# The merge of the first mixer's two branches: 64 fp32 products become 192 products of high and low parts

## Chip, cores, metric

The kernel runs on one core of one Trainium2 chip. The metric is the device time of one execution in microseconds (us), as the median of several runs. Five engines work side by side and meet only at semaphores: TensorE (PE; the loads of its stationary operand are shown as PEld), VectorE (DVE), ScalarE (ACT), GpSimd (POOL) and SyncE (SP), which here only issues loads of weights.

## What is computed

Two transformer blocks, one after the other, over 256 tokens of width 1024. The first block is a feed-forward layer, a mixer, and another feed-forward layer. The change is in the mixer's last part:

```python
o_a = o_a * jax.nn.silu(gog...)                    # gated linear attention, normed and gated
y_a = o_a.reshape(B, S, GLA_V_W) @ w_br_gla        # 256x512 @ 512x1024
y_b = o_b....reshape(B, S, MOBA_W) @ w_br_moba     # block attention, 256x512 @ 512x1024
merged = jax.nn.sigmoid(ga) * y_a + jax.nn.sigmoid(gb) * y_b
return merged @ w_out                              # 256x1024 @ 1024x1024
```

`ga` and `gb` are the last 2048 columns of the mixer's input projection (16 gate tiles of 128 columns).

## The kernel before

**Split products.** Almost every matrix product with a large weight is made of three: an activation `x` is held as `x_hi + x_lo` and a weight as `whi + wlo` (type fp32r), and `whi x_hi + whi x_lo + wlo x_hi` is summed in PSUM. One item of weights is 128x1024 (512 KB). Its way: SyncE loads it into one of 6 places of `raw`; ScalarE copies it rounded into one of 4 places of `whi` ("high half", L2139); VectorE subtracts that from `raw` into `wlo` ("low half", L1331); TensorE multiplies. A place of `raw` is free for the next load when its low half is done, a place of `whi`/`wlo` when TensorE has finished with it (`tile`).

**One stream.** `weight_stream` lists all items in the order of use. Each engine walks it with its own `Cursor`: `take()` moves to the next item and splits ahead up to `LOOK` = 2 items, so where a split stands on ScalarE and VectorE follows from where `take()` is called there. Between the weights stand items `ada`: slices of the modulation weights, which VectorE multiplies and sums into a row (`scalar_tensor_tensor`, L1343) and frees at once.

**Order around the change** (`block1_mix`, on each engine). TensorE does the 16 gate tiles, 24 products each. Between them a `tick` runs a piece of the two attentions, written as generators: their last pieces are the transposes of `o_a` (`gla_oT`) and the products that give `o_b` (`moba_o`). ScalarE copies both from PSUM into `oaT` and `obT` (L2344, L2365). On VectorE the head sums of the norm of `o_a` (L1610 to L1612), a power on GpSimd (L2723) and two multiplies (L1618, L1620) come before the transposes. Behind that power GpSimd issues a load of 2 MB (`mem_b<-memory`). Ahead of the last gate tile TensorE sums the row of modulation (L488), for which all 8 `ada` steps must be done.

Then the merge, 8 blocks of 128 columns, in pairs that share two items. TensorE makes both branch products of a block in fp32 right from `raw` (L859; no split: items of kind `raw`, which hold their places until a whole pair is done). VectorE multiplies with the two gates (L1728, which waits once for the sigmoid of all gates on ScalarE, L2395), adds the two (L1731); ScalarE copies the sum rounded into `mhi` (L2403); VectorE subtracts into `mlo` (L1735). The output projection `w_out` follows: 8 items, 12 products of 512 columns each (L563 to L565), four items for each half of the columns.

Of the kernel before, what the change touches and what calls it, by code (L numbers as in the profile page):

```python
# [33 lines left out]
class Book:  # L34
# [20 lines left out]
    def up(self, name, *key):  # L55
        return self.step(name, key, 1)
# [12 lines left out]
class Cursor:  # L69


    def __init__(self, stream):
        self.stream, self.next_item, self.split, self.held = stream, 0, 0, set()
        self.held = {j for j, item in enumerate(stream) if item[0] == "raw"}

    def blocked(self):
        return any(j <= self.split - NRAW for j in self.held)

    def upto(self, last):
        first = self.split  # L80
        while self.split <= last and not self.blocked():
            self.split += 1
        return range(first, self.split)
# [20 lines left out]
    def done(self, j):  # L104
        return j < self.split

    def drop(self, j):
        self.held.discard(j)

# [51 lines left out]
def weight_stream():  # L161

    ff1 = ffn_stream("ff1_gu", "ff1_dn")
    mods = [("mod", "w_mod", c, k) for k in range(8) for c in range(2)]
    stream = ff1[:1] + mods[:2] + ff1[1:2] + mods[2:4] + ff1[2:3] + mods[4:]
    stream += weave(ff1[3:-4], ada(2) + late(3, 4, 6, 7)) + ff1[-4:] + weights("xa_wk", 2)
    w1 = (weights("w_in_s", 4) + weights("w_in_m", 4) + weights("w_in_s", 8, a=4)
          + weights("w_in_m", 4, a=8) + weights("w_in_m", 4, a=4) + weights("w_in_s", 16, a=12))  # L170
    stream += w1[:32] + weave(w1[32:], ada(5))
    for n in range(4):
        stream += weights("w_br_gla", 1, "raw", n) + weights("w_br_moba", 1, "raw", n)
    stream += weights("w_out", 8) + weights("xa_wk", 2, a=6)
# [95 lines left out]
def program(nc, D, out, stack, book):  # L270
# [23 lines left out]

    mem_a, mem_b = inside("mem_a", 24160, 4096), inside("mem_b", 20832, 4096)
    Ft = sb("Ft", [128, FSIZE])
    ids = sb("ids", [128, 256], U32)
# [53 lines left out]
    gates2 = mem(X + 14752, 4096).rearrange("p (c n i) -> p c n i", c=2, n=8)  # L351
    oaT, obT = mem(X + 5120, 1024), mem(X, 1024)
    mpr, mrg = mem(X + 3072, 1024), mem(X + 4096, 512)
    restmp = {"ff1": mem(X + 2816, 2048), "mix": mem(X + 2816, 2048), "ff2": mem(X + 2816, 2048)}
# [57 lines left out]
    nth = {j: i for i, j in split_at.items()}  # L412
    raws = [j for j in range(items) if stream[j][0] == "raw"]
    ada_at = {stream[j][2:]: j for j in range(items) if stream[j][0] == "ada"}
# [42 lines left out]
    def tensor_engine():  # L457
# [244 lines left out]
        def gla():  # L702
# [78 lines left out]
            for q in range(2):  # L781
                o = bank(("gla_oT", q))
                if q == 0:
                    t.wait_ge(*at("gla_v", "out"))
                for k in range(2):
                    for r in range(2):
                        c = r * 512 + (2 * q + k) * 128
                        ins = t.transpose(o[:, k * 256 + r * 128:k * 256 + r * 128 + 128], oa[:, c:c + 128],
                                          ident)
                ins.then_inc(*up("gla_t", "oT", q))  # L790
                give(("gla_oT", q), "gla_a", "oT", q)

        def moba():
# [20 lines left out]
            for q in range(2):  # L814
# [10 lines left out]
                ins.then_inc(*up("moba_t", "o", q))  # L825
                give(("moba_o", q), "moba_a", "o", q)

        def block1_mix():
# [18 lines left out]
            for n in range(8):  # L847
                if n % 2 == 0:
                    ja, jm = cur.take()[0], cur.take()[0]
                    t.wait_ge(*at(f"raw{ja % NRAW}", ja))  # L850
                    t.wait_ge(*at(f"raw{jm % NRAW}", jm))
                o = bank(("merge", n))
                if n == 0:
                    t.wait_ge(*at("gla_a", "oT", 1))
                    t.wait_ge(*at("moba_a", "o", 1))
# [5 lines left out]
                ins.then_inc(*up("br", n))  # L861
                if n % 2:
                    cur.drop(ja)
                    cur.drop(jm)
                give(("merge", n), "merge", n, "prod")
# [454 lines left out]
    def vector_engine():  # L1320
# [305 lines left out]
        def gla():  # L1626
# [50 lines left out]
            yield  # L1677
            yield

        def moba():  # L1680
# [18 lines left out]
            yield  # L1699
            yield  # L1700

        def block1_mix():
# [16 lines left out]
            for n in range(8):  # L1719
                if n % 2 == 0:  # L1720
                    ja, jm = take(), take()
                x, y = (n % 2) * 512, (n % 2) * 256
                v.wait_ge(*at("br", n))
                if n == 0:
                    v.wait_ge(*at("half"))
                if n > 1:
# [9 lines left out]
                                ALU.subtract).then_inc(*up("mlo", n))  # L1736
                if n % 2:
                    cur.drop(ja)
                    cur.drop(jm)
            ada_poll()  # L1740
# [387 lines left out]
    def scalar_engine():  # L2128
# [182 lines left out]
        def gla():  # L2311
# [30 lines left out]
            for q in range(2):  # L2342
                a.wait_ge(*at("gla_t", "oT", q))
                a.activation(oaT[:, q * 512:(q + 1) * 512], spot["gla_oT", q], ACT.Copy).then_inc(*up("gla_a", "oT", q))  # L2344

        def moba():
# [16 lines left out]
            for q in range(2):  # L2363
                a.wait_ge(*at("moba_t", "o", q))
                a.activation(obT[:, q * 512:(q + 1) * 512], spot["moba_o", q], ACT.Copy).then_inc(*up("moba_a", "o", q))  # L2365

        def block1_mix():
# [30 lines left out]
            for n in range(8):  # L2398
                if n % 2 == 0:
                    ja, jm = take(), take()  # L2400
                c, y = slice(n * 256, (n + 1) * 256), (n % 2) * 256
                a.wait_ge(*at("merge", n, "sum"))
                a.activation(m[0][:, c], mrg[:, y:y + 256], ACT.Copy).then_inc(*up("mhi", n))  # L2403
                if n % 2:
                    cur.drop(ja)
                    cur.drop(jm)
            for _ in range(8):
# [422 lines left out]
    def sync_engine():  # L2830
        s = nc.sync
        for j, (kind, name, *i) in enumerate(stream):
            if j >= NRAW:
# [3 lines left out]
                elif stream[k][0] == "mod" and stream[k][2] == 0 and stream[k][3] < NMOD:  # L2837
                    s.wait_ge(*at("ada_t", "shift", stream[k][3]))
                elif stream[k][0] in SUMS:
                    s.wait_ge(*at("ada", k))  # L2840
                else:
                    s.wait_ge(*at("br", 2 * (raws.index(k) // 2) + 1))
            src = D[name][GATES.index(i[0]), i[1]] if kind == "ada" else D[name][MODS.index(i[0]), i[1]] if kind == "mod" else D[name][i[0]]
# [162 lines left out]
```

## Time and profile before

| what | value |
|---|---|
| timed runs, median of 3 | 1647.37 us (1646.9 to 1648.84) |
| the profiled execution, its own time | 1645.41 us |
| its span, first to last instruction | 1644.1 us |
| mean granted clock of TensorE | 0.982 |
| busy: TensorE, VectorE, ScalarE, GpSimd | 91%, 64%, 44%, 21% of the span |
| the 128 records of the fp32 branch products (L859) | 27.8 us busy |

An fp32 product stands in the trace as two records, an fp32r product as one. Matmul records overlap, so the distance from start to start is the price of one, not its duration. On VectorE and ScalarE the next instruction starts a little ahead of the end of the one before, where it need not wait for it.

### The profile page before, as it was taken

What the parts mean: (1) busy time and instruction counts of PE and PEld (TensorE: products, weight loads), DVE (VectorE), ACT (ScalarE), POOL (GpSimd) and SP (SyncE); (2) the same over time, 40 slices, a digit from 0 to 9 for tenths busy, and PEclk for the clock granted to TensorE, in tenths of its full rate; (3) what the DMA queues carried; (4) which work ended last, traced back from release to release, by engine and by line L of the source; (5) the groups of instructions that cost most, each with busy time, mean ns of one, the idle gap of its engine ahead of it and who ended that gap; (6) DMA issues with size and microseconds to landing.
All of it is one profiled execution on the core that took longest, in us unless ns stands there. A gap on an engine that the chain in (4) does not pass through costs nothing.

```text
span 1644.1 us, 21501 instructions
## 1 busy us (share of the span) xinstructions
PE 1498.3 (91%) x7908; PEld 1105.2 (67%) x7908; DVE 1057.2 (64%) x1962; ACT 722.9 (44%) x1581; POOL 337.0 (21%) x326
## 2 busy tenths in 40 slices
PE   6999999999999999898999989988988888888776
PEld 6899998889899998888996665544433343333222
DVE  5687774656666656658653275667677677676654
ACT  4445455454354344654241143444444444444443
POOL 0200010000010000100001033434354444444441
PEclk9999999999999999899999999999999999999999
DMA  8988884437667656333342479999999999999995
GB/s 330 384 285 309 297 302 134 150 119 273 214 189 239 213 183 224 119 120 95 99 141 106 176 285 341 399 421 421 421 421 421 421 421 422 421 421 422 421 422 246
DMA packets 91738, 470.48 MB, mean 286 GB/s; under 512 B 10864, under 2 KB 11024, under 8 KB 58096
## 3 DMA queue, kind: packets, MB, share of 16 engines
q0 software_dynamic: 40096, 284.39, 42.5%
q1 hardware_dynamic: 50688, 183.52, 32.5%
q8 instruction: 63, 1.03, 0.3%
q10 hardware_dynamic: 848, 1.18, 0.2%
q14 instruction: 43, 0.35, 0.1%
HBM read 462.51 MB, written 4.46 MB: 284 GB/s over the span
## 4 chain that ended last, share of the span: by engine, by line
PE 58%; DMA 25%; DVE 8%; ACT 6%; issue 2%; POOL 1%; SPq 0%; ACTq 0%; DVEq 0%; POOLq 0%
DMA Ft<-peer_uv,ids 20%; PE ps L1303 8%; PE ps L519 7%; PE ps L520 7%; PE ps L521 7%; PE ps L1123 3%; DVE Ft L2115 2%; PE ps L644 2%; PE ps L645 2%; PE ps L646 2%; DMA uhi<-peer_uv,ids 2%; PE ps L563 2%; PE ps L1206 2%; PE ps L565 2%; PE ps L564 2%
## 5 line engine op out<-in xcount | busy, mean ns | idle before, releaser
L1303 PE MATMUL ps<-Ft 128*128 128x512 f32 x792 | 387.8, 625 | 80.6 <-ACT Ft L2683 79.6
L1303 PEld LDWEIGHTS ps<-Ft 128*128 128x128 f32 x792 | 145.7, 196 | 300.5 <-ACT Ft L2683 167.8
L2115 DVE CUSTOM_DVE_ANT_0 Ft<-Ft 128x1024 f32<-128x1024 f32 x198 | 242.6, 1225 | 147.4 <-DMA Ft<-peer_uv,ids 138.1
L1331 DVE TENSOR_TENSOR wlo<-raw,whi 128x1024 fp32r<-128x1024 f32 x228 | 275.8, 1233 | 87.0 <-ACT whi L2139 86.1
L519 PE MATMUL ps<-uhi,whi 128*128 128x256 f32 x1088 | 314.0, 289 | 9.1 <-DVE wlo L1331 6.0
L520 PE MATMUL ps<-ulo,whi 128*128 128x256 f32 x1088 | 309.7, 285 | 0.0
L521 PE MATMUL ps<-uhi,wlo 128*128 128x256 f32 x1088 | 309.5, 284 | 0.0
L2816 POOL DMA_INDIRECT Ft<-peer_uv,ids x198 | 218.7, 1104 | 302.3 <-PE ps L1303 273.6
L2139 ACT ACTIVATE whi<-raw 128x1024 fp32r<-128x1024 f32 x228 | 232.4, 1050 | 35.0 <-DMA raw<-ff_gu 11.2
L519 PEld LDWEIGHTS ps<-uhi,whi 128*128 128x128 f32 x1088 | 210.4, 193 | 13.8 <-issue 6.9
L520 PEld LDWEIGHTS ps<-ulo,whi 128*128 128x128 f32 x1088 | 210.6, 194 | 2.0 <-issue 0.7
L521 PEld LDWEIGHTS ps<-uhi,wlo 128*128 128x128 f32 x1088 | 210.4, 193 | 0.0
L2677 ACT ACTIVATE Ft<-Ft 128x1 f32<-128x1 f32 x256 | 51.7, 202 | 346.3 <-DVE Ft L2115 345.8
L2683 ACT ACTIVATE Ft<-Ft 128x128 f32<-128x128 f32 x256 | 102.7, 401 | 8.4
L2260 ACT ACTIVATE Ft<-ps 128x256 f32<-128x256 f32 x44 | 16.9, 383 | 159.3 <-PE ps L521 159.3
L2680 ACT ACTIVATE Ft<-Ft 128x1 f32<-128x1 f32 x256 | 75.4, 294 | 8.3
L644 PE MATMUL ps<-whi,mhi 128*128 128x512 f32 x176 | 70.0, 398 | 1.0 <-DVE wlo L1331 1.0
L645 PE MATMUL ps<-wlo,mhi 128*128 128x512 f32 x176 | 69.4, 394 | 0.0
L1546 DVE TENSOR_TENSOR Ft<-ps,Ft 128x256 f32<-128x256 f32 x44 | 18.7, 424 | 78.9 <-ACT Ft L2260 78.9
L646 PE MATMUL ps<-whi,mlo 128*128 128x512 f32 x176 | 69.0, 392 | 0.0
L2745 POOL TENSOR_TENSOR Ft<-Ft 128x512 f32<-128x512 f32 x6 | 8.6, 1453 | 282.3 <-DVE Ft L1468 282.3
L1303 PE MATMUL ps<-mlo,Ft 128*128 128x512 f32 x116 | 56.8, 612 | 10.2 <-ACT Ft L2683 10.1
(453 smaller groups left out, 2257.7 us busy)
## 6 DMA issues: line engine op xcount, KB each, us to landing
raw<-ff_gu SPq DMA_DIRECT2D x88, 512.0 KB, 5.0
raw<-w_mod SPq DMA_DIRECT2D x48, 512.0 KB, 5.6
raw<-ff_dn SPq DMA_DIRECT2D x44, 512.0 KB, 5.2
raw<-w_in SPq DMA_DIRECT2D x32, 512.0 KB, 3.7
raw<-w_in_s SPq DMA_DIRECT2D x28, 512.0 KB, 3.6
raw<-w_ada SPq DMA_DIRECT2D x24, 512.0 KB, 6.0
raw<-w_out SPq DMA_DIRECT2D x14, 512.0 KB, 3.9
raw<-w_in_m SPq DMA_DIRECT2D x12, 512.0 KB, 3.7
```

Source lines behind the costliest of these rows:

```text
L519: t.matmul(o, hi[:, c], x[0][:, i], start=(k == 0), stop=False)
L520: t.matmul(o, hi[:, c], x[1][:, i], start=False, stop=False)
L521: return t.matmul(o, lo[:, c], x[0][:, i], start=False, stop=(k == 7))
L644: t.matmul(acc[n, r], m[0][:, c], a, start=(f == 0), stop=False)
L645: t.matmul(acc[n, r], m[0][:, c], b, start=False, stop=False)
L646: return t.matmul(acc[n, r], m[1][:, c], a, start=False, stop=(f == 21))
L1303: ins = t.matmul(acc[r][c], diag[n % NDIAG], gbuf[SEAT[n]][:, 1024 + c * 512:1024 + (c + 1) * 512], start=False, stop=(n % 128 == 127))
L1331: v.tensor_tensor(lo, raw_slot(j), hi.bitcast(F32), ALU.subtract).then_inc(*up("lo", j))
L2115: v.tensor_tensor_reduce(pjunk, gbuf[SEAT[n]][:, 0:1024], xn[:, q // 8, :], 1.0, 0.0, ALU.mult, ALU.add, dots[:, n:n + 1]).then_inc(*up("d ...
L2139: a.activation(split_slot(j)[0], raw_slot(j), ACT.Copy).then_inc(*up("hi", j))
L2683: a.activation(diag[n % NDIAG], ident, ACT.Copy, scale=wgt[:, c]).then_inc(*up("diag", n))
L2816: p.indirect_dma_start(gbuf[SEAT[n]], None, D["peer_uv"], bass.IndirectOffsetOnAxis(ap=ids[:, n:n + 1], axis=0)).then_inc(*land(f"gather{S ...
```

## The change

The branch weights become ordinary items of the stream: ScalarE and VectorE split them, and TensorE makes three fp32r products for each fp32 one, so 192 for 64. The two activations are split as well: ScalarE's copies now write the high parts (`oa_hi`, `ob_hi`), and VectorE makes the low parts from PSUM (`rest_of`, 4 subtractions of 128x512). With that the items that held their places in `raw` are gone, and the two PSUM tiles are given free by VectorE and no longer by ScalarE.

```diff
-    def blocked(self):
-        return any(j <= self.split - NRAW for j in self.held)
...
-        stream += weights("w_br_gla", 1, "raw", n) + weights("w_br_moba", 1, "raw", n)
+        stream += weights("w_br_gla", 1, a=n) + weights("w_br_moba", 1, a=n)
...
@@ tensor_engine, block1_mix
-                    t.wait_ge(*at(f"raw{ja % NRAW}", ja))
-                    t.wait_ge(*at(f"raw{jm % NRAW}", jm))
+                    t.wait_ge(*at("lo", jm))
...
-                for src, j, c in ((oaT, ja, 0), (obT, jm, 256)):
+                for (lo, hi), j, c in ((oaT, ja, 0), (obT, jm, 256)):
+                    whole, rest = split_slot(j)
                     for k in range(4):
-                        a = (n % 2) * 512 + k * 128
-                        ins = t.matmul(o[:, c:c + 256], raw_slot(j)[:, a:a + 128],
-                                       src[:, k * 256:(k + 1) * 256], start=(k == 0), stop=(k == 3))
+                        a = slice((n % 2) * 512 + k * 128, (n % 2) * 512 + k * 128 + 128)
+                        i = slice(k * 256, (k + 1) * 256)
+                        t.matmul(o[:, c:c + 256], whole[:, a], hi[:, i], start=(k == 0), stop=False)
+                        t.matmul(o[:, c:c + 256], whole[:, a], lo[:, i], start=False, stop=False)
+                        ins = t.matmul(o[:, c:c + 256], rest[:, a], hi[:, i], start=False, stop=(k == 3))
...
@@ vector_engine, at the end of gla() and of moba()
+            for q in range(2):
+                rest_of(oaT, "gla", spot["gla_oT", q], q, "oT")
+
+        def rest_of(x, name, o, q, key):
+            c = slice(q * 512, (q + 1) * 512)
+            v.wait_ge(*at(name + "_a", key, q))
+            v.tensor_tensor(x[0][:, c], o, x[1][:, c].bitcast(F32), ALU.subtract).then_inc(*up(name + "_v", key, q))
...
+            for q in range(2):
+                rest_of(obT, "moba", spot["moba_o", q], q, "o")
...
@@ scalar_engine, the copies of gla() and of moba()
-                a.activation(oaT[:, q * 512:(q + 1) * 512], spot["gla_oT", q], ACT.Copy).then_inc(*up("gla_a", "oT", q))
+                a.activation(oaT[1][:, q * 512:(q + 1) * 512], spot["gla_oT", q], ACT.Copy).then_inc(*up("gla_a", "oT", q))
```

How the instructions stand on ScalarE around the merge, as a difference from before to after: L2395 is the sigmoid of the gates, L2139 a high half of a weight, L2403 the rounded copy of a block's sum.

```order
 L2395 ACT_TABLE_LOAD
 L2395 ACTIVATE Ft<-Ft 128x2x1024 x2
-L2403 ACTIVATE mhi<-Ft 128x256 x6
+L2139 ACTIVATE whi<-raw 128x1024 x2
+L2403 ACTIVATE mhi<-Ft 128x256 x2
+L2139 ACTIVATE whi<-raw 128x1024 x2
+L2403 ACTIVATE mhi<-Ft 128x256 x2
+L2139 ACTIVATE whi<-raw 128x1024 x2
+L2403 ACTIVATE mhi<-Ft 128x256 x2
 L2139 ACTIVATE whi<-raw 128x1024 x2
 L2403 ACTIVATE mhi<-Ft 128x256 x2
```

The high halves of the second pair of branch weights now stand between the sigmoid and the first copy, and those of the third and fourth pair behind the copies of the pair before.

VectorE at the same place, after the change: L1373 is the row of modulation (L1379 before), L1325 a low half (L1331 before), L1731, L1734 and L1738 the merge product, the sum and the low part of a block (L1728, L1731 and L1735 before).

```order
L1373 TENSOR_TENSOR Ft<-ps,Ft 128x1024 [waits bg5,ada_t]
L1325 TENSOR_TENSOR wlo<-raw,whi 128x1024 [waits hi] x3
L1731 TENSOR_TENSOR Ft<-ps,Ft 128x512 [waits half,br]
L1734 TENSOR_TENSOR Ft<-Ft 128x256 [waits merge]
L1738 TENSOR_TENSOR mlo<-Ft,mhi 128x256 [waits mhi]
L1731 TENSOR_TENSOR Ft<-ps,Ft 128x512 [waits tile]
L1734 TENSOR_TENSOR Ft<-Ft 128x256 [waits merge]
L1738 TENSOR_TENSOR mlo<-Ft,mhi 128x256 [waits mhi]
L1325 TENSOR_TENSOR wlo<-raw,whi 128x1024 [waits hi] x2
L1731 TENSOR_TENSOR Ft<-ps,Ft 128x512 [waits mlo,br]
```

Before, the first merge product stood right behind the row of modulation, and no low half stood between the blocks until the last pair; now three stand ahead of the first, and two ahead of each later pair.

VectorE in the gate stage, after the change: L1679 is the new subtraction, L1604 to L1606 the head sums (L1610 to L1612 before), L1612 and L1614 the two multiplies (L1618 and L1620 before).

```order
L1325 TENSOR_TENSOR wlo<-raw,whi 128x1024 [waits hi]
L1679 TENSOR_TENSOR ob_lo<-ps,ob_hi 128x512 [waits moba_a] x2
L1604 TENSOR_TENSOR Ft<-Ft 128x1024 [waits gla_a]
L1605 TENSOR_REDUCE Ft<-Ft 128x8 [waits hn]
L1606 TENSOR_SCALAR Ft<-Ft 128x8 [waits hn]
L1325 TENSOR_TENSOR wlo<-raw,whi 128x1024 [waits hi]
L1612 TENSOR_TENSOR Ft<-Ft 128x1024 [waits hnp,gla_v]
L1614 TENSOR_TENSOR Ft<-Ft 128x1024 [waits hn]
```

The two subtractions for `obT` stand ahead of the head sums and wait for ScalarE's two copies; those for `oaT` stand some ten rows further down, between two gate weights.

## Rows read from the trace of the kernel before

**Rows 1.** The page's first part: busy time, share of span, instructions.
```profile
PE 1498.3 (91%) x7908; PEld 1105.2 (67%) x7908; DVE 1057.2 (64%) x1962; ACT 722.9 (44%) x1581; POOL 337.0 (21%) x326
```
**Rows 2.** Chain of waits, 340 to 480 us: start, length, what.
```profile
396.39 1.72 PE ps L488 x4
...
400.98 27.63 PE ps L859 x128
```
**Rows 3.** Timeline of TensorE: start, length, instruction; a gate tile, output projection.
```profile
378.88 0.36 PE L519 MATMUL ps<-uhi,whi 128*128 128x256 f32 x1
...
399.85 0.28 PE L520 MATMUL ps<-ulo,whi 128*128 128x256 f32 x1
...
399.97 0.28 PE L521 MATMUL ps<-uhi,wlo 128*128 128x256 f32 x1
...
428.25 0.58 PE L563 MATMUL ps<-whi,mhi 128*128 128x512 f32 x1
...
439.37 0.39 PE L563 MATMUL ps<-whi,mhi 128*128 128x512 f32 x1
```
**Rows 4.** Timeline, the merge's start; in brackets idle time ahead and its releaser.
```profile
401.01 0.38 ACT L2148 ACTIVATE Ft<-ps 128x256 f32<-128x256 f32 x1 [4.20 <-PE ps L521]
...
402.71 3.71 ACT L2395 ACTIVATE Ft<-Ft 128x2048 f32<-128x2048 f32 x2
406.52 0.69 DVE L1728 TENSOR_TENSOR Ft<-ps,Ft 128x512 f32<-128x512 f32 x1 [7.15 <-ACT Ft L2395]
...
408.56 0.68 DVE L1728 TENSOR_TENSOR Ft<-ps,Ft 128x512 f32<-128x512 f32 x1
```
**Rows 5.** Timeline, blocks 5 and 6 with two splits between them.
```profile
421.74 0.69 DVE L1728 TENSOR_TENSOR Ft<-ps,Ft 128x512 f32<-128x512 f32 x1 [1.39 <-PE ps L859]
...
422.92 0.42 ACT L2403 ACTIVATE mhi<-Ft 128x256 fp32r<-128x256 f32 x1 [3.03 <-DVE Ft L1731]
423.24 1.99 ACT L2139 ACTIVATE whi<-raw 128x1024 fp32r<-128x1024 f32 x2
...
424.31 2.36 DVE L1331 TENSOR_TENSOR wlo<-raw,whi 128x1024 fp32r<-128x1024 f32 x2 [0.52 <-ACT whi L2139]
426.59 0.69 DVE L1728 TENSOR_TENSOR Ft<-ps,Ft 128x512 f32<-128x512 f32 x1
```
**Rows 6.** Timeline of VectorE, ScalarE and GpSimd in the gate stage.
```profile
366.83 1.22 DVE L1610 TENSOR_TENSOR Ft<-Ft 128x1024 f32<-128x1024 f32 x1
...
369.60 1.66 POOL L2723 TENSOR_TENSOR Ft<-Ft 128x8 f32<-128x8 f32 x1 [124.68 <-DVE Ft L1612]
...
369.66 0.60 ACT L2365 ACTIVATE Ft<-ps 128x512 f32<-128x512 f32 x1 [0.74 <-PE ps L824]
...
372.38 1.22 DVE L1618 TENSOR_TENSOR Ft<-Ft 128x1024 f32<-128x1024 f32 x1
...
375.43 1.22 DVE L1331 TENSOR_TENSOR wlo<-raw,whi 128x1024 fp32r<-128x1024 f32 x1
...
377.77 1.22 DVE L1331 TENSOR_TENSOR wlo<-raw,whi 128x1024 fp32r<-128x1024 f32 x1
...
391.56 1.06 ACT L2139 ACTIVATE whi<-raw 128x1024 fp32r<-128x1024 f32 x1 [0.50 <-DMA raw<-w_in_s]
...
393.80 1.28 DVE L1343 SCALAR_TENSOR_TENSOR Ft<-raw,Ft 128x1024 f32<-128x1024 f32 x1
```
**Rows 7.** Groups of instructions by line, shapes apart: busy, mean ns, idle before.
```profile
L1728 DVE TENSOR_TENSOR Ft<-ps,Ft 128x512 f32<-128x512 f32 x8 | 5.5, 690 | 12.1 <-ACT Ft L2395 7.1 <-PE ps L859 4.9
```
**Rows 8.** Windows: length, busy by engine, PEclk, DMA share, GB/s.
```profile
374.00:398.00 24.00, 24.00 (x193) 23.04 (x192) 18.29 (x16) 10.41 (x16) 0.00 (x0) 1.00 1.00 397
347.76:351.17 3.41, 3.20 (x15) 3.23 (x16) 2.53 (x6) 2.64 (x4) 0.00 (x0) 0.50 0.59 159
```
**Rows 9.** Timeline of TensorE, a tile that waited for its low half.
```profile
347.97 0.55 PE L519 MATMUL ps<-uhi,whi 128*128 128x256 f32 x1 [2.48 <-DVE wlo L1331]
```

More of the change, by code:

```diff
@@ L72, in __init__ @@
     def __init__(self, stream):
-        self.stream, self.next_item, self.split, self.held = stream, 0, 0, set()
-        self.held = {j for j, item in enumerate(stream) if item[0] == "raw"}
-    def blocked(self):
-        return any(j <= self.split - NRAW for j in self.held)
+        self.stream, self.next_item, self.split = stream, 0, 0
     def upto(self, last):
         first = self.split
-        while self.split <= last and not self.blocked():
-            self.split += 1
+        self.split = max(first, last + 1)
         return range(first, self.split)
@@ L105, in done @@
         return j < self.split
-    def drop(self, j):
-        self.held.discard(j)
 def bc(ap, shape):
@@ L295, in program @@
     mem_a, mem_b = inside("mem_a", 24160, 4096), inside("mem_b", 20832, 4096)
+    oaT = inside("oa_lo", 14784, 1024), inside("oa_hi", 15808, 1024)
+    obT = inside("ob_lo", 12224, 1024), inside("ob_hi", 10688, 1024)
     Ft = sb("Ft", [128, FSIZE])
@@ L351, in program @@
     gates2 = mem(X + 14752, 4096).rearrange("p (c n i) -> p c n i", c=2, n=8)
-    oaT, obT = mem(X + 5120, 1024), mem(X, 1024)
-    mpr, mrg = mem(X + 3072, 1024), mem(X + 4096, 512)
+    mpr, mrg = mem(X + 3072, 1024), mem(X + 2560, 512)
     restmp = {"ff1": mem(X + 2816, 2048), "mix": mem(X + 2816, 2048), "ff2": mem(X + 2816, 2048)}
@@ L412, in program @@
     nth = {j: i for i, j in split_at.items()}
-    raws = [j for j in range(items) if stream[j][0] == "raw"]
     ada_at = {stream[j][2:]: j for j in range(items) if stream[j][0] == "ada"}
@@ L790, in gla @@
                 ins.then_inc(*up("gla_t", "oT", q))
-                give(("gla_oT", q), "gla_a", "oT", q)
+                give(("gla_oT", q), "gla_v", "oT", q)
         def moba():
@@ L825, in moba @@
                 ins.then_inc(*up("moba_t", "o", q))
-                give(("moba_o", q), "moba_a", "o", q)
+                give(("moba_o", q), "moba_v", "o", q)
         def block1_mix():
@@ L849, in block1_mix @@
                     ja, jm = cur.take()[0], cur.take()[0]
-                    t.wait_ge(*at(f"raw{ja % NRAW}", ja))
-                    t.wait_ge(*at(f"raw{jm % NRAW}", jm))
+                    t.wait_ge(*at("lo", jm))
                 o = bank(("merge", n))
                 if n == 0:
-                    t.wait_ge(*at("gla_a", "oT", 1))
-                    t.wait_ge(*at("moba_a", "o", 1))
-                for src, j, c in ((oaT, ja, 0), (obT, jm, 256)):
+                    t.wait_ge(*at("gla_v", "oT", 1))
+                    t.wait_ge(*at("moba_v", "o", 1))
+                for (lo, hi), j, c in ((oaT, ja, 0), (obT, jm, 256)):
+                    whole, rest = split_slot(j)
                     for k in range(4):
-                        a = (n % 2) * 512 + k * 128
-                        ins = t.matmul(o[:, c:c + 256], raw_slot(j)[:, a:a + 128],
-                                       src[:, k * 256:(k + 1) * 256], start=(k == 0), stop=(k == 3))
[L861 to L864, printed above, removed]
+                        a = slice((n % 2) * 512 + k * 128, (n % 2) * 512 + k * 128 + 128)
[3 more added lines that the diff above has]
+                        ins = t.matmul(o[:, c:c + 256], rest[:, a], hi[:, i], start=False, stop=(k == 3))
+                    if n % 2:
+                        ins.then_inc(*up("tile", j))
+                if n % 2 == 0:
+                    ins.then_inc(*up("br", n))
                 give(("merge", n), "merge", n, "prod")
@@ L1722, in block1_mix @@
                 x, y = (n % 2) * 512, (n % 2) * 256
-                v.wait_ge(*at("br", n))
+                v.wait_ge(*at("tile", jm) if n % 2 else at("br", n))
                 if n == 0:
@@ L1736, in block1_mix @@
                                 ALU.subtract).then_inc(*up("mlo", n))
-                if n % 2:
-                    cur.drop(ja)
-                    cur.drop(jm)
             ada_poll()
@@ L2364, in moba @@
                 a.wait_ge(*at("moba_t", "o", q))
-                a.activation(obT[:, q * 512:(q + 1) * 512], spot["moba_o", q], ACT.Copy).then_inc(*up("moba_a", "o", q))
+                a.activation(obT[1][:, q * 512:(q + 1) * 512], spot["moba_o", q], ACT.Copy).then_inc(*up("moba_a", "o", q))
         def block1_mix():
@@ L2403, in block1_mix @@
                 a.activation(m[0][:, c], mrg[:, y:y + 256], ACT.Copy).then_inc(*up("mhi", n))
-                if n % 2:
-                    cur.drop(ja)
-                    cur.drop(jm)
             for _ in range(8):
@@ L2838, in sync_engine @@
                     s.wait_ge(*at("ada_t", "shift", stream[k][3]))
-                elif stream[k][0] in SUMS:
+                else:
                     s.wait_ge(*at("ada", k))
-                else:
-                    s.wait_ge(*at("br", 2 * (raws.index(k) // 2) + 1))
             src = D[name][GATES.index(i[0]), i[1]] if kind == "ada" else D[name][MODS.index(i[0]), i[1]] if kind == "mod" else D[name][i[0]]
```

## Prediction

> **What bounds the kernel now.** The page's first part [rows 1] has TensorE busy for 91% of the span, VectorE for 64%, ScalarE for 44%: an average over many stages, which makes TensorE the first suspect and nothing more. The stage that is changed is read from the chain of waits in order of time [rows 2]. There the 128 records of the two branches (64 fp32 products, two records each) are one piece of 27.63 us, with TensorE ahead of it and behind it: in this stage TensorE ends last, and a microsecond saved on it there would be a microsecond of the run. The timeline then says who else works. ScalarE copies the last gate out at 401.01 us, works on a sigmoid until 402.71 + 3.71 = 406.42, and only then may VectorE start its first merge (406.52) [rows 4]. VectorE and ScalarE still keep up before the end, because they have nothing else to do: one column block costs them 408.56 - 406.52 = 2.04 us, TensorE 27.63 / 8 = 3.45. At the second place, the gate tiles ahead of the merge, TensorE also runs without a break, but the transfers do too: from 374 to 398 us the DMA share is 1.00 at 397 GB/s [rows 8].
>
> **What the change does to TensorE alone.** 64 fp32 products go, 192 short ones come. The short form has the shape of the gate tiles' products, which follow each other every 0.12 us [rows 3], so 192 cost 23.0 us in place of 27.6: **-4.6 us**, if nobody makes TensorE wait. TensorE waits in two places, though.
>
> The Trainium skill, page "FP8 and Floating Point Precision", section "TensorE Precision Notes", says that true FP32 is four passes through the array. By that rule three products would cost three quarters, an estimate of 20.7 us and a gain of 6.9 us; the trace disagrees, since 0.36 us for three against 27.63 / 64 = 0.43 for one fp32 product is 0.83, and the row is what the sum goes by.
>
> **Term A, the gate stage: the low halves of the two activations.** Four new subtractions on VectorE, 0.69 us each by the merge product, which also reads 512 columns of PSUM [rows 7]. The two for the second branch stand ahead of the head sums (L1610 before) and wait for ScalarE's second copy, which ends at 369.66 + 0.60 = 370.26 [rows 6]. Queued behind that wait is everything on VectorE: L1610 goes from 366.83 to about 370.95, 4.1 us late; GpSimd's power, which began 2.77 us after L1610, goes to 373.7 and ends 1.66 later at 375.4; L1618, at 372.38 before, starts then, 3.0 us late. The low half of the tenth gate weight follows it at 375.43 + 3.0 and ends at 379.7. TensorE takes that tile up at 378.88 [rows 3]: **0.85 us late**. The two subtractions for the first branch come one gate later and use up 1.4 us of the slack that each gate gives back: 2.34 us on VectorE for a weight and a step of the modulation sum (375.43 to 377.77), 24 x 0.12 = 2.88 on TensorE, so 0.54 a gate. From below I take 0.85. From above: GpSimd's 2 MB load of the memory tokens is issued right behind the power, so 4.1 us late, and SyncE loads a weight only when a low half is done; the queues are full until 398 [rows 8], and the last gate weights were used as they landed (391.56) [rows 6]. If all the later loads are 4.1 us late, the last step of the modulation sum ends at 393.80 + 1.28 + 4.1 = 399.2, and TensorE, which has to wait for it ahead of the last gate, wanted it at 396.39 [rows 2]: 2.8 us. The weight loads themselves are queued only about 2.4 us late (SyncE follows the low halves), and VectorE regains 0.54 a gate for some five gates, so I stay nearer to the lower end: **A = +1.5 us** (0.85 to 2.8).
>
> **Term B, the merge.** The order of ScalarE and VectorE decides it. The first pair of branch weights is split during the last gates. The second pair's high halves stand behind the sigmoid on ScalarE, and its low halves stand ahead of the first merge product on VectorE. Count from the last gate's end, with A left out:
> - ScalarE frees at 406.4. Two high halves take 1.99 us, the first low half starts 1.07 after the first high half (423.24 to 424.31), two low halves take 2.36 and the next merge product starts 2.28 after the first of them (426.59) [rows 5]. So the low halves are done at 406.4 + 1.07 + 2.36 = 409.8, and the first merge product starts at 409.7 in place of 406.5.
> - TensorE does blocks 0 and 1 in 48 x 0.12 = 5.76 us, until 406.6, and waits until 409.8: 3.2 us lost.
> - From there each pair of blocks is a ring through VectorE and ScalarE: product to next product 2.04 [rows 4], second product to its next high half 422.92 - 421.74 + 0.32 = 1.50, then 1.07 and 2.28: 6.89 us. The stretch 421.74 to 426.59 is this ring seen once in the trace, since two weights of the output projection were split there. TensorE needs 5.76 for a pair and waits 1.1 each time. The ring is as slow as the fp32 products were (6.9 a pair): the gain is gone.
> - Merge products of blocks 0, 2, 4, 6 start at 409.7, 416.6, 423.5, 430.4. Low halves for the last pair are done at 423.6, so TensorE ends the last block at 429.4, against 428.25 before [rows 3]. The first two weights of the output projection are split in the last ring, and TensorE runs through them: 24 x 0.227 + 0.2 = 5.6 us, until 435.0. (0.227 us a product: 48 from 428.25 to 439.37, less 0.2 for the start.)
> - The third weight's high half stands behind the last block on ScalarE: 430.4 + 2.04 + 1.50 = 433.9; its low half starts 1.07 later and ends at 436.2. TensorE waits 1.2 us, then needs 5.7 for the third and fourth: 441.9, where it was at 439.37 before. **B = +2.5 us.** Later weights are split while TensorE works on these (a low half every 1.14, a tile of TensorE 2.7), as before.
>
> The 8 more splits on ScalarE and VectorE are inside B; branch weights loaded earlier free nothing that is waited for. What follows hangs on TensorE's chain, so the delay goes through to the end.
>
> **Sum.** A + B = 1.5 + 2.5 = **+4.0 us**. The profiled execution took 1645.41 us, so it would be 1649.4; the median of the timed runs is 1647.37, and the forecast for a timed run is **1651.4 us**. About 0.2%, 3.3 us, is what a measurement of this kernel can tell from no change.
>
> **Rivals.**
> - *The gain is kept* (0.10). If the ring took under 5.76 us a pair and the second pair were split ahead of the sigmoid, TensorE would keep its 4.6 us: 1642.8. For it speaks only the average of rows 1; against it, that the trace shows the ring at its price. (By the skill's four passes it would be 1640.5.)
> - *Hidden in the gate stage* (0.26). If the gate stage takes back its lateness before the last gate, A is near 0 and B alone stays, 2.5 us: 1649.9, within 0.2%. It decides at A + B = 3.3, so at A = 0.8, just below my lower bound.
> - *The clock falls* (0.12). TensorE stood still for 2.48 us before 347.97 [rows 9], and from 347.76 the granted clock was 0.50, 1.2 GHz, for 3.41 us [rows 8]. The new wait of 3.2 us is longer. In the first pairs a fall is covered by TensorE's wait of 1.1 us a pair; if it falls into the output projection, half of 3.41, 1.7 us, is lost on the path: with A at 2.0 this gives 1653.6. The Trainium skill says the same in "TensorE: Matmul & The Clock Gate", section "Why this matters for your kernels": gaps between bursts of matmuls throttle the clock. By that rule the trace agrees at 347.76.
>
> My own case has 0.52. Slower comes from it and from the clock (0.64), same from the second rival (0.26), faster from the first (0.10). A from 0.85 to 2.8 gives 1650.7 to 1652.7; with a lost clock stretch 1654; taking in most of the second rival, the range is 1648.5 to 1654.0, which leaves out the first rival and little else.
>
> **What would show it.** Right: 192 branch products 0.12 us apart in groups of 48, with TensorE waiting some 3 us after the first group and about 1 us after the next two, each ended by a low half; the first merge product some 8.7 us after the last gate (5.5 before); a wait on the third output weight; the tenth gate tile waiting under 1 us for its low half. Wrong: no wait after the first 48, the last modulation step not later against TensorE than before, or a clock below 1.00 in the projection.

## The result, and the profile after

The changed kernel takes 1652.92 us (median of 14 runs, 1650.49 to 1656.62), the kernel before 1648.85 us on the same chip (14 runs, 1645.43 to 1651.47). The ratio is **1.003**, with a 95% interval of 1.0021 to 1.0039: slower by some 4.9 us (3.5 to 6.4); the two medians are 4.1 us apart. The profiled execution took 1651.29 us, its span is 1650.0 us.

The page's first part of the changed kernel:

```profile
PE 1496.5 (91%) x7972; PEld 1108.5 (67%) x7972; DVE 1068.1 (65%) x1974; ACT 728.9 (44%) x1589; POOL 342.2 (21%) x326
```

Against [rows 1] TensorE is busy 1.8 us less, and the run is longer. So TensorE must stand still somewhere, and the view that names such places is that of its waits. Between 365 and 460 us the kernel before has none. The changed kernel, columns: engine, tile and line, what ended the wait; us in total, times, longest:

```profile
PE ps L852 <- DVE wlo L1325: 3.5, 2, 3.1
PE ps L511 <- DVE wlo L1325: 1.1, 2, 0.7
PE ps L555 <- DVE wlo L1325: 1.0, 1, 1.0
PE ps L780 <- DVE Ft L1614: 0.7, 1, 0.7
PE ps L480 <- DVE Ft L1337: 0.4, 1, 0.4
```

Three of them (L780, L511, L480) lie in the gate stage, two (L852, L555) in the merge and the output projection. Every one is ended by VectorE. The run of the changed kernel is 1.09 us ahead of the one before where the stage begins, so 1.09 is added to its times wherever they are held against [rows 2 to 6]. The place is ScalarE's copy of the seventh gate, here in the timeline of the kernel before and then of the changed one:

```profile
372.53 0.38 ACT L2148 ACTIVATE Ft<-ps 128x256 f32<-128x256 f32 x1 [1.33 <-PE ps L521]
```

```profile
371.44 0.38 ACT L2148 ACTIVATE Ft<-ps 128x256 f32<-128x256 f32 x1 [1.33 <-PE ps L513]
```

**The gate stage.** Timeline of the changed kernel, four engines:

```profile
367.85 0.69 DVE L1679 TENSOR_TENSOR ob_lo<-ps,ob_hi 128x512 fp32r<-128x512 f32 x1 [2.04 <-ACT ob_hi L2365]
369.19 0.69 DVE L1679 TENSOR_TENSOR ob_lo<-ps,ob_hi 128x512 fp32r<-128x512 f32 x1 [0.65 <-ACT ob_hi L2365]
369.80 1.22 DVE L1604 TENSOR_TENSOR Ft<-Ft 128x1024 f32<-128x1024 f32 x1
...
372.38 1.22 DVE L1325 TENSOR_TENSOR wlo<-raw,whi 128x1024 fp32r<-128x1024 f32 x1
372.56 2.56 POOL L2720 TENSOR_TENSOR Ft<-Ft 128x8 f32<-128x8 f32 x1 [128.81 <-DVE Ft L1606]
375.10 0.59 POOL L2773 DMA_DIRECT2D mem_b<-memory  x1
375.23 1.23 DVE L1612 TENSOR_TENSOR Ft<-Ft 128x1024 f32<-128x1024 f32 x1 [1.63 <-POOL Ft L2720]
...
377.86 1.06 PE L780 MATMUL ps<-Ft 128*128 128x128 f32 x8 [0.70 <-DVE Ft L1614]
379.66 0.35 PE L511 MATMUL ps<-uhi,whi 128*128 128x256 f32 x1 [0.73 <-DVE wlo L1325]
386.57 1.06 ACT L2139 ACTIVATE whi<-raw 128x1024 fp32r<-128x1024 f32 x1 [3.38 <-DMA raw<-w_in_s]
389.04 0.36 PE L511 MATMUL ps<-uhi,whi 128*128 128x256 f32 x1 [0.41 <-DVE wlo L1325]
394.69 1.06 ACT L2139 ACTIVATE whi<-raw 128x1024 fp32r<-128x1024 f32 x1 [1.33 <-DMA raw<-w_in_s]
398.36 1.95 PE L480 MATMUL ps<-Ft 128*128 128x512 f32 x4 [0.41 <-DVE Ft L1337]
```

The head sums (369.80, before 366.83) are 4.06 us late, as the waits of 2.04 and 0.65 us ahead of the subtractions say. GpSimd's power begins 4.05 late and lasts 2.56 us in place of 1.66 [rows 6]. L1612 is therefore 3.94 late (375.23 + 1.09 - 372.38), the tenth gate tile 1.87 (379.66 + 1.09 - 378.88 [rows 3]), and the last gate weight's high half, which waits for its load, 4.2 (394.69 + 1.09 - 391.56).

SyncE asks for a load when a low half or a step of the row of modulation has freed a place. The first request here is 2.2 us late, and the next four are 3.95 late, because the instructions of VectorE that they follow stand behind L1612 and L1614. The first of these four, in the kernel before and in the changed one:

```profile
375.55 0.33 SPq L2844 DMA_DIRECT2D raw<-w_ada  x1
```

```profile
378.41 0.33 SPq L2839 DMA_DIRECT2D raw<-w_ada  x1
```

The windows say what that did to the transfers. Columns: window, its length, busy time of PE, PEld, DVE, ACT and POOL (instructions), PEclk, DMA share, GB/s. First the kernel before, then the changed one at the same places of the program, with two windows of its merge and output projection:

```profile
371.00:374.00 3.00, 3.00 (x27) 3.00 (x26) 2.73 (x3) 1.60 (x3) 0.82 (x2) 1.00 0.59 131
374.00:377.00 3.00, 3.00 (x27) 3.00 (x26) 3.00 (x4) 1.33 (x2) 0.00 (x0) 1.00 0.98 404
```

```profile
370.00:373.00 3.00, 3.00 (x27) 3.00 (x26) 2.93 (x4) 1.51 (x3) 0.43 (x1) 1.00 0.01 3
373.00:376.00 3.00, 3.00 (x27) 3.00 (x26) 1.37 (x2) 1.33 (x2) 2.69 (x2) 1.00 0.46 109
376.00:379.00 3.00, 2.22 (x18) 1.81 (x16) 2.97 (x4) 0.86 (x2) 0.00 (x0) 1.00 0.87 284
...
412.00:415.40 3.40, 3.37 (x15) 3.37 (x16) 2.45 (x5) 0.78 (x3) 0.00 (x0) 0.50 0.78 276
...
431.50:464.00 32.50, 31.48 (x177) 27.22 (x176) 24.14 (x31) 17.54 (x29) 8.12 (x11) 1.00 0.59 190
```

While VectorE is late no place of `raw` comes free and GpSimd's 2 MB are not asked for: the DMA share is 0.01 and 0.46 where it was 0.59 and 0.98. That is (0.58 + 0.52) x 3 = 3.3 us of full transfer, gone just ahead of a stretch in which the DMA share was 1.00 [rows 8]. The next four windows of 3 us lose another 0.7 (0.87, 0.98, 0.94 and 1.04 against 0.97, 1.03, 1.02 and 1.03). The 4.0 us in all come close to the 4.2 by which the last gate weight is late.

TensorE is 1.87 us late at the tenth gate tile and 2.5 at the thirteenth, which waits for the low half of a weight that had landed late (386.57, 389.04). At the row of modulation, which waits for the last `ada` step, it is 3.2 late (398.36 + 1.09 - 396.23). The last gate's copy comes 31.79 us behind the seventh's, 28.48 before: **3.3 us lost in the gate stage.** That the two windows alone also give 3.3 is a coincidence.

**The merge.** Timeline of the changed kernel:

```profile
403.23 0.38 ACT L2148 ACTIVATE Ft<-ps 128x256 f32<-128x256 f32 x1 [3.51 <-PE ps L513]
408.54 1.99 ACT L2139 ACTIVATE whi<-raw 128x1024 fp32r<-128x1024 f32 x2
409.61 2.36 DVE L1325 TENSOR_TENSOR wlo<-raw,whi 128x1024 fp32r<-128x1024 f32 x2 [6.91 <-ACT whi L2139]
411.89 0.68 DVE L1731 TENSOR_TENSOR Ft<-ps,Ft 128x512 f32<-128x512 f32 x1
412.03 0.58 PE L852 MATMUL ps<-oa_hi,whi 128*128 128x256 f32 x1 [3.08 <-DVE wlo L1325]
...
418.71 0.68 DVE L1731 TENSOR_TENSOR Ft<-ps,Ft 128x512 f32<-128x512 f32 x1
425.67 0.39 PE L852 MATMUL ps<-oa_hi,whi 128*128 128x256 f32 x1 [0.39 <-DVE wlo L1325]
438.18 0.50 PE L555 MATMUL ps<-whi,mhi 128*128 128x512 f32 x1 [1.02 <-DVE wlo L1325]
443.79 0.39 PE L555 MATMUL ps<-whi,mhi 128*128 128x512 f32 x1
```

The first merge product starts 8.66 us behind the last gate's copy (5.51 before [rows 4]), the pairs follow each other every 6.82 us (411.89 to 418.71), and TensorE waits 3.08 us after its first 48 products, 0.39 ahead of the last pair and 1.02 for the third weight of the projection. The second half of the projection starts 40.56 us behind the last gate's copy (443.79 - 403.23), where it was 38.36: **2.2 us lost in the merge.**

### The profile page after: what moved, and what is told of

It is laid out like the page before. It is cut to its first block, busy times and chain, and to the rows that moved or that the text cites. A ratio compares the mean times of both kernels' runs of the same rounds, so it can differ in the third digit from the quotient of the medians.

```text
span 1650.0 us, 21656 instructions
## 1 busy us (share of the span) xinstructions
PE 1496.5 (91%) x7972; PEld 1108.5 (67%) x7972; DVE 1068.1 (65%) x1974; ACT 728.9 (44%) x1589; POOL 342.2 (21%) x326
## 3 DMA queue, kind: packets, MB, share of 16 engines
q8 instruction: 63, 1.03, 0.3%
## 4 chain that ended last, share of the span: by engine, by line
PE 49%; DMA 24%; issue 11%; DVE 9%; ACT 7%; POOL 1%; SPq 0%; ACTq 0%; POOLq 0%; DVEq 0%
DMA Ft<-peer_uv,ids 16%; PE ps L1297 9%; PE ps L511 5%; PE ps L513 5%; PE ps L512 5%; DMA uhi<-peer_uv,ids 4%; PE ps L1117 3%; PE ps L636 2%; PE ps L637 2%; DVE Ft L2115 2%; PE ps L638 2%; PE ps L1200 2%; DVE wlo L1325 2%; PE ps L555 1%; PE ps L960 1%
## 5 line engine op out<-in xcount | busy, mean ns | idle before, releaser
L1297 PE MATMUL ps<-Ft 128*128 128x512 f32 x792 | 382.2, 618 | 83.9 <-ACT Ft L2680 83.0
L1325 DVE TENSOR_TENSOR wlo<-raw,whi 128x1024 fp32r<-128x1024 f32 x236 | 285.1, 1232 | 92.0 <-ACT whi L2139 91.6
L511 PE MATMUL ps<-uhi,whi 128*128 128x256 f32 x1088 | 315.2, 290 | 10.4 <-DVE wlo L1325 7.2
L2813 POOL DMA_INDIRECT Ft<-peer_uv,ids x198 | 224.1, 1132 | 296.6 <-PE ps L1297 266.9
L2139 ACT ACTIVATE whi<-raw 128x1024 fp32r<-128x1024 f32 x236 | 240.1, 1049 | 39.5 <-DMA raw<-ff_gu 10.5
L511 PEld LDWEIGHTS ps<-uhi,whi 128*128 128x128 f32 x1088 | 211.6, 194 | 15.2 <-issue 8.4
L1297 PE MATMUL ps<-uhi,Ft 128*128 128x512 f32 x116 | 58.1, 625 | 10.6 <-ACT Ft L2680 10.5
```

The source lines that it names most:

```text
L511: t.matmul(o, hi[:, c], x[0][:, i], start=(k == 0), stop=False)
L1297: ins = t.matmul(acc[r][c], diag[n % NDIAG], gbuf[SEAT[n]][:, 1024 + c * 512:1024 + (c + 1) * 512], start=False, stop=(n % 128 == 127))
L1325: v.tensor_tensor(lo, raw_slot(j), hi.bitcast(F32), ALU.subtract).then_inc(*up("lo", j))
L2139: a.activation(split_slot(j)[0], raw_slot(j), ACT.Copy).then_inc(*up("hi", j))
L2813: p.indirect_dma_start(gbuf[SEAT[n]], None, D["peer_uv"], bass.IndirectOffsetOnAxis(ap=ids[:, n:n + 1], axis=0)).then_inc(*land(f"gather{S ...
```

## Experiments

Each profile is read at four places: the seventh gate's copy, the last gate's copy, the first merge product, and the first product of the second half of the output projection. The stretch between the first and the last of them holds all that the change touches; it is 66.84 us before (28.48 + 38.36). What lies behind it is the same program in all kernels.

| kernel | seventh to last gate's copy, us | from there to the first merge product | to the second half of the projection | stretch against before | from there to the end | ratio of timed runs (95%) |
|---|---|---|---|---|---|---|
| before | 28.48 | 5.51 | 38.36 | | 1204.7 | |
| before, profiled again | 28.48 | 5.51 | 38.35 | 0.0 | 1207.3 | one run |
| the change | 31.79 | 8.66 | 40.56 | +5.5 | 1206.2 | 1.003 (1.0021 to 1.0039) |
| a_alone | 31.69 | 5.50 | 38.35 | +3.2 | 1207.0 | 1.0031 (1.0019 to 1.0042) |
| b_alone | 28.48 | 8.66 | 40.56 | +2.2 | 1208.0 | 1.001 (1.0001 to 1.0019) |
| ob_behind_sums | 28.48 | 8.67 | 40.55 | +2.2 | 1208.4 | 1.0018 (1.001 to 1.0027) |
| second_pair_early | 31.86 | 7.40 | 39.36 | +4.4 | 1207.7 | 1.0029 (1.0018 to 1.004) |
| both_orders | 28.48 | 7.41 | 39.35 | +1.0 | 1207.0 | 1.001 (1.0001 to 1.0019) |
| split_ahead_of_sums | 31.96 | 8.67 | 40.57 | +5.7 | 1205.2 | one run |
| split_between_blocks | 28.48 | 6.46 | 35.88 | -2.5 | 1207.0 | 0.999 (0.9981 to 0.9999) |
| split_one_block_sooner | 28.48 | 6.46 | 33.85 | **-4.5** | 1205.4 | **0.9967** (0.9957 to 0.9978) |

The stretch repeats to 0.01 us in the two profiles of the kernel before, the rest varies between 1204.7 and 1208.4 us without regard to the edit. So the mechanism is read from the stretch, and the timed ratio says whether it reaches the end.

**a_alone**: the kernel before with the four subtractions and what goes with them (TensorE waits for them ahead of the merge, and VectorE frees the two PSUM tiles), and nothing else of the change.

```diff
 kernel before, vector_engine, gla() and moba()
+            for q in range(2):
+                rest_of(oa_rest, oaT, "gla", spot["gla_oT", q], q, "oT")
...
+            for q in range(2):
+                rest_of(ob_rest, obT, "moba", spot["moba_o", q], q, "o")
```

> The kernel before with the four subtractions alone added, at the places where the change puts them; the branch products stay in fp32, the weights unsplit, and what the subtractions write is read by nobody. Two-term theory (gate stage 3.3 us late by the subtractions, merge 2.2 us late by the splits): the last gate tile ends about 3.3 us later against the stage's start than before, the merge is as before, and the whole is 2.4 to 3.3 us slower (2.4 if the slower power on GpSimd was chance). Rival, that the gate stage was late through the added splits and loads of branch weights: 0 to 0.9 us slower.

Measured: 1651.97 us against 1647.78, by the ratio 5.1 us (3.1 to 6.9), where 2.4 to 3.3 were expected. The gate stage loses 3.2 us, the merge nothing. Nearly the whole of the 3.3 us comes with the subtractions; the new splits and the earlier branch loads add 0.1 at most.

**b_alone**: the change without the four subtractions; the product that would read a low part repeats the one behind it.

```diff
 the change, tensor_engine and vector_engine
-                        t.matmul(o[:, c:c + 256], whole[:, a], lo[:, i], start=False, stop=False)
+                        t.matmul(o[:, c:c + 256], rest[:, a], hi[:, i], start=False, stop=False)
...
-                rest_of(oaT, "gla", spot["gla_oT", q], q, "oT")
...
-                rest_of(obT, "moba", spot["moba_o", q], q, "o")
```

> The changed kernel without the four subtractions: the low parts of the two activations are left out of the result, and the third product of each group repeats another one so that the count of 192 stays. Two-term theory: the last gate tile ends within 0.4 us of before, the ring of 6.9 us a pair and the wait of 3 us after the first 48 products stay, and the whole is about 2.2 us slower than before. Rival: 4.5 us or more slower, with the gate stage still 3 us late.

Measured: 1649.81 us against 1647.78. The gate stage is that of before to the hundredth, the merge that of the change. The two losses add up: 3.2 + 2.2 against 5.5.

**ob_behind_sums**: the change with the two subtractions for `obT` behind the head sums.

```diff
 the change, vector_engine
             head_sums("gla", oa, 8, lev[0], hst_a, "gla_a", "o", 1)
+            for q in range(2):
+                rest_of(obT, "moba", spot["moba_o", q], q, "o")
             yield
...
-            for q in range(2):
-                rest_of(obT, "moba", spot["moba_o", q], q, "o")
```

> The changed kernel with the two subtractions for obT moved behind the head sums on VectorE, into a stretch where it waited for a high half anyway. Two-term theory with the order as the cause of the gate term: head sums and power start as early as before, the last gate ends 0 to 0.8 us late, the merge is as in the changed kernel, the whole 2.2 to 3.0 us slower than before. Rival, that the work itself (2.8 us more on VectorE) or the power on GpSimd is the cause: still 4.5 us or more slower.

Measured: 1650.94 us against 1647.78, and the gate stage is back at 28.48 us. The power, and the transfers from 374 to 398 us in the clock of the kernel before (373.52 to 397.52 here); first the timeline of this kernel, then its window:

```profile
369.12 1.66 POOL L2720 TENSOR_TENSOR Ft<-Ft 128x8 f32<-128x8 f32 x1 [124.74 <-DVE Ft L1606]
...
369.81 0.69 DVE L1681 TENSOR_TENSOR ob_lo<-ps,ob_hi 128x512 fp32r<-128x512 f32 x1 [0.19 <-ACT ob_hi L2365]
```

```profile
373.52:397.52 24.00, 24.00 (x193) 23.04 (x192) 20.71 (x19) 12.42 (x18) 0.00 (x0) 1.00 1.01 402
```

The same four subtractions cost nothing when the two that wait stand behind what others wait for. The transfers are full again.

**second_pair_early**: the change with the second pair of branch weights split ahead of the sigmoid.

```diff
 the change, vector_engine and scalar_engine, ahead of the merge
+            lows(cur.ahead(4))
...
+            highs(cur.ahead(4))
             a.wait_ge(*at("gatesc", "gates", 15))
```

> The changed kernel with the second pair of branch weights split ahead of the sigmoid of the gates. Theory, that the ring through VectorE and ScalarE starts late and sets the end: the sigmoid starts 2 us later, the first merge product stands 7.5 us behind the last gate in place of 8.7, TensorE no longer waits after the first 48 products but later in the ring, and the whole is 1.2 us faster than the changed kernel (about 4 us slower than before). Rival, that the wait of 3.1 us on TensorE is lost as such: 3.1 us faster than the changed kernel. Rival, that the start doesn't matter: the same as the changed kernel.

Measured: 1653.1 us against 1647.78. In the stretch the edit gives 1.1 us (5.5 to 4.4), all of it from the first merge product (8.66 to 7.40); the ring of the later pairs stays at 6.83 to 6.90. TensorE's wait of 3.0 us isn't gone: it stands after the second 48 products and no longer after the first, as the theory has it. The timed ratio doesn't show the gain: 1.1 us is 0.07%, and its interval is 0.22% wide. That the time did not follow was no evidence against it.

**both_orders**: the two edits together, which tells whether that microsecond is real.

```diff
 ob_behind_sums, vector_engine and scalar_engine, ahead of the merge
+            lows(cur.ahead(4))
...
+            highs(cur.ahead(4))
```

> The changed kernel with both of the earlier edits: the two subtractions for the second branch stand behind the head sums, and the second pair of branch weights is split ahead of the sigmoid. The first edit alone took the last gate's end back to the place it had before (28.48 us behind the seventh gate's copy), the second brought the first merge product from 8.7 to 7.4 us behind that end. Theory (the order on VectorE costs the whole of term A, and the start of the merge counts for what is left of B): gate stage 0.0 us late, GpSimd's power 1.66 us, first merge product at +7.4, the three later pairs of blocks still 6.8 to 6.9 us apart, so about 2.2 - 1.2 = 1.0 us over the kernel before, ratio about 1.0006. Rival (the ring sets the end whatever the start is): +2.2 us, ratio 1.0014.

Measured: 1648.62 us against 1647.22, stretch +1.0 as expected. What is left over the kernel before is the ring.

**split_ahead_of_sums**: the change with one low half moved from beside GpSimd's power to ahead of the head sums.

```diff
 the change, vector_engine, moba()
             for q in range(2):
                 rest_of(obT, "moba", spot["moba_o", q], q, "o")
+            lows(cur.ahead(3))
```

> The changed kernel with one VectorE instruction moved: the low half of one gate weight, which ran beside GpSimd's power, stands ahead of the head sums (still behind the two subtractions). Theory (GpSimd is slowed by a VectorE instruction that reads both operands from SBUF, 128x1024): the power takes 1.66 us, as before the change, in place of 2.56; it starts 1.1 us later, so the last gate is late by about the same, 3.2 to 3.6 us. Rival (the power is slow for another reason, such as the DMA traffic at that time): 2.5 us again.

Measured: one run of 1652.95 us. Timeline of this kernel:

```profile
372.61 1.23 DVE L1325 TENSOR_TENSOR wlo<-raw,whi 128x1024 fp32r<-128x1024 f32 x1 [0.25 <-ACT whi L2140]
...
376.52 1.66 POOL L2721 TENSOR_TENSOR Ft<-Ft 128x8 f32<-128x8 f32 x1 [130.26 <-DVE Ft L1606]
```

The power is back at 1.66 us, so the 0.9 us more came from the low half that ran beside it. The gate stage is 3.5 us late (31.96), in the expected 3.2 to 3.6 and no less than in the change: the low half costs VectorE its 1.1 us either way.

**before_again**: the kernel before, profiled once more.

> The kernel before once more, for a second profile: its first profile lies 2 to 3 us under the median of its timed runs, and all five profiles taken since are 1.9 to 4 us later than it behind the merge, in two steps near 735 and 866 us, whatever was edited. Theory (those two steps are of the run, not of the edits): this profile has them too, and a time of 1647 to 1649 us. Rival (the edits cause them): no steps, 1645 to 1646 us.

Measured: one run of 1646.86 us, just under the 1647 to 1649 expected; stretch unchanged, the rest 2.6 us longer than in the first profile. Half right: of the two steps the one near 866 us is there, the one near 735 us isn't. That one, 1.6 us more idle time ahead of a copy on ScalarE, stands in five of the nine edited kernels (the change, a_alone, b_alone, ob_behind_sums, split_one_block_sooner) and not in the other four, so neither step is bound to an edit; what makes them was not followed.

**split_between_blocks**: the subtractions behind the head sums, the third branch weight split ahead of the last gate's copy, the fourth between that copy and the sigmoid (the expectation puts it ahead of the copy), and then one split in each block.

```diff
 ob_behind_sums, vector_engine (scalar_engine likewise, with highs)
+            lows(cur.upto(first_br + 3))
             for n in range(8):
                 if n % 2 == 0:
-                    ja, jm = take(), take()
+                    ja, jm = take(0), take(0)
...
+                if n:
+                    lows(cur.upto(first_br + 3 + n))
                 v.wait_ge(*at("mhi", n))
```

> The changed kernel with the subtractions behind the head sums, the fourth head-branch weight split ahead of the last gate's copy, and from there one weight split in each column block, between the block's sum and its low part, in place of two splits behind every second block; each weight is split two blocks ahead. Theory (the ring of two splits behind a pair of blocks is what eats TensorE's 4.6 us, and it is a matter of order alone): VectorE and ScalarE stay under TensorE's 2.88 us a block, TensorE runs through all eight blocks without a wait over 0.5 us, the second half of the output projection starts about 34.2 us behind the last gate's copy (38.4 before), and the whole is 3 to 4 us faster than before, ratio 0.998. Rival (VectorE's and ScalarE's work, not its order, is too much for 2.88 us a block): some 3 us a block and waits at each, ratio 1.000 or more.

Measured: 1645.21 us against 1647.22. Half right: the ring is gone and the kernel is ahead of the one before, but one wait is left, and the second half of the projection starts at 35.88 and not at 34.2. Timeline of this kernel:

```profile
410.89 0.68 DVE L1734 TENSOR_TENSOR Ft<-ps,Ft 128x512 f32<-128x512 f32 x1
411.61 0.43 DVE L1737 TENSOR_TENSOR Ft<-Ft 128x256 f32<-128x256 f32 x1
411.95 1.22 DVE L1327 TENSOR_TENSOR wlo<-raw,whi 128x1024 fp32r<-128x1024 f32 x1
413.08 0.42 DVE L1743 TENSOR_TENSOR mlo<-Ft,mhi 128x256 fp32r<-128x256 f32 x1
413.22 0.39 PE L854 MATMUL ps<-oa_hi,whi 128*128 128x256 f32 x1 [1.88 <-DVE wlo L1327]
413.42 0.69 DVE L1734 TENSOR_TENSOR Ft<-ps,Ft 128x512 f32<-128x512 f32 x1
```

A block costs VectorE 413.42 - 410.89 = 2.53 us with its split in it, less than TensorE's 2.88. The low half stands where VectorE would wait for ScalarE's `mhi`. The wait is one of the start: the sixth branch weight is split in the third block.

**split_one_block_sooner**: the same, each split one block sooner.

```diff
 split_between_blocks, vector_engine (scalar_engine likewise)
-                if n:
-                    lows(cur.upto(first_br + 3 + n))
+                lows(cur.upto(first_br + 4 + n))
```

> The version with one split in each column block, with each split one block sooner: the fifth branch weight is split in block 0, between the block's sum and its low part, the sixth in block 1, and so on. What was left in that version was one wait of TensorE for 1.9 us, after the first four blocks, for the low half of the sixth branch weight. Theory (that weight's low half is done one block of VectorE, 2.5 us, sooner, and ScalarE makes the high half in the time in which it waits for the first sum): the wait shrinks to 0.5 us or less, the second half of the output projection starts about 34.5 us behind the last gate's copy (35.9 in that version, 38.4 before), and the whole is 3 to 4 us faster than the kernel before, ratio 0.998. Rival (the split in block 0 delays every later merge product by 1.1 us and the wait only moves to a later block): 35.5 us or more, ratio 0.999.

Measured: **1642.05 us against 1648.06**, by the ratio 5.4 us faster (3.6 to 7.1), and 33.85 in place of 34.5: better than expected. From the last gate to the second half of the projection TensorE waits for nothing. Timeline of this kernel, the last branch product, the first of the projection and the first of its second half:

```profile
423.75 0.28 PE L856 MATMUL ps<-ob_hi,wlo 128*128 128x256 f32 x1
423.87 0.40 PE L557 MATMUL ps<-whi,mhi 128*128 128x512 f32 x1
...
434.78 0.39 PE L557 MATMUL ps<-whi,mhi 128*128 128x512 f32 x1
```

The 192 products and the four weights behind them take TensorE 4.5 us less than before. The merge's new form was worth what the count says; the order of the splits had spent it.

## Why the prediction was right, and where a size was off

The forecast was 1651.4 us, 4.0 over the kernel before, slower; measured were 4.9 (3.5 to 6.4), and 5.5 in the stretch. The mechanism held in both places, and one term was mis-sized: A lies outside the range that was given for it. The result still lies in the range of the whole, since B came out 0.3 lower and that range was wide. That the medians differ by 4.1, almost the forecast, is luck: the terms as read from the traces give 5.5.

- **TensorE alone, -4.6.** Right: 192 products at 0.12 us, and with nobody in its way the stretch keeps 4.5 (split_one_block_sooner).
- **Term A, +1.5 (0.85 to 2.8): mis-sized, it measured 3.3.** The chain up to the power came as worked out (head sums 4.06 late for 4.1). The lower bound of 0.85 is 0.8 by its own sum (379.7 - 378.88), and three things in it and behind it were too small. The power was taken at its old 1.66 us; it took 2.56, so L1612 is 3.94 late and not 3.0. The transposes, which come before the tenth gate tile on TensorE, wait for L1614 and were left out (0.70); the tile is 1.87 late and not 0.85. And the step that decided the size, "the weight loads themselves are queued only about 2.4 us late", failed: that holds for the first load (2.2), the next four loads were asked for 3.95 late. VectorE's lost time can only be regained if weights are there, and the last gate weight came 4.2 late. The forecast's own upper case had the last modulation step end at 399.2; it ended at 396.94 + 1.28 + 1.09 = 399.3. The row that spoke for that case, a DMA share of 1.00 [rows 8], had been read and then outweighed by a count of VectorE's slack.
- **Term B, +2.5: right, it measured 2.2.** First merge product at 8.7 (8.66), a ring of 6.89 (6.82), a wait on the third weight of 1.2 (1.02). Of the expected waits of 1.1 us ahead of the next two pairs one was not there and one was 0.39, because TensorE worked through part of the second pair at half its clock (window 412.00 to 415.40).
- **The clock.** It fell behind the wait of 3.08 us as in [rows 8, 9], to 0.50, 1.2 GHz, and cost nothing, since it fell where TensorE would have waited for the ring. In the projection it was 1.00 (window 431.50 to 464.00). The rival's fall came, its price did not.
- **Hidden in the gate stage.** Fell: nothing of A was taken back, TensorE's lateness grew from 1.87 us at the tenth gate tile to 3.3 at the last. The condition named for it, A under 0.8, was far off.
- **The gain is kept.** Not with this order; with split_one_block_sooner, which has what the rival asked for (under 5.76 us a pair, with 5.07 between the first merge products of the first two pairs, and the second pair split ahead of the sigmoid), it is: -4.5 us in the stretch, where the rival gave -4.6.

What sets the end of the gate stage can be read by setting the traces side by side: the time from the seventh gate's copy to the high half of the last gate weight, which in each of them starts when the load has landed, and from there to the last gate's copy.

| kernel | to the last gate weight's high half, us | from there to the last gate's copy |
|---|---|---|
| before | 19.03 | 9.45 |
| both_orders | 19.60 | 8.88 |
| a_alone | 23.16 | 8.53 |
| the change | 23.25 | 8.54 |
| second_pair_early | 23.33 | 8.53 |
| split_ahead_of_sums | 23.45 | 8.51 |

In the four kernels that lose time here the second figure is the same, though in split_ahead_of_sums the tenth gate tile is 2.46 us late and in the change 1.87. So the late loads set the size of A: their lateness, less some 0.9 us of slack (9.45 against 8.53). A lateness of 0.6 (both_orders) costs nothing. What the longer power alone would have cost is not shown: ob_behind_sums takes it away together with the late head sums, split_ahead_of_sums only exchanges one delay for another.

## What to carry to other kernels

When work moves from the engine that is the bound to others that look idle, write down where each new instruction stands in their queues: the same eight splits and four subtractions gave +5.5 us or -4.5 us by order alone. Put an instruction that waits behind those that others wait for, and put new work where the engine waits for a partner anyway. In a stretch where the DMA share is near 1.00, look at who frees the buffers: here its delay became a delay of the last load (4.2 us), and of the end less 0.9, whatever slack VectorE itself had.

## What the hardware showed that was not expected

GpSimd's power on 128x8 takes 1.66 us beside VectorE's subtractions from PSUM (ob_behind_sums, split_ahead_of_sums with VectorE at rest), and 2.56 us when a 128x1024 subtraction with both operands in SBUF has begun 0.18 or 0.19 us ahead of it (the change, a_alone and second_pair_early). The Trainium skill has a rule for it, in "SBUF — State Buffer", section "SBUF: two separate sides": a VectorE instruction with two SBUF inputs and a GpSimd instruction that reads SBUF share a pair of ports, and the one that starts first has it until its end. The trace agrees: the subtraction ends at 372.38 + 1.22 = 373.60, and 1.66 us from there is 375.26, where GpSimd ended at 375.12, 0.14 earlier. The prediction had not weighed it.
